# A decoder layer on eight cores: bias table shifted on chip, nine w_up units in fp16 halves, last w_down block by column halves

**Profiler page.** How to read it: one execution, slowest core, us unless ns; L and a number is a source line. 1 busy time by engine, 2 the same in 40 slices (tenths; PEclk the granted TensorE clock), 3 DMA queues, 4 the chain that set the end, 5 groups by cost and what they waited for, 6 DMA issues and landing times.

```text
span 162.6 us, 2182 instructions; the slowest of 8 cores (160.9 to 162.6 us)
## 1 busy us (share of the span) xinstructions
PE 148.4 (91%) x881; PEld 73.1 (45%) x881; DVE 62.7 (39%) x103; ACT 60.4 (37%) x91; POOL 14.3 (9%) x41
## 2 busy tenths in 40 slices
PE   6995969999999999999999989999999999996760
PEld 6993923444444446546653655333334433322110
DVE  4047689997589934894010461000000000000022
ACT  3526599696377665434102121014015620000020
POOL 5511103030005000002001010010000000000000
PEclk9999999999999999999999999999999999999996
DMA  5999999999999999999999999999999999999702
GB/s 187 212 286 325 335 333 343 333 326 271 311 347 337 325 315 343 341 322 337 343 333 341 347 324 331 343 343 320 318 292 306 322 345 316 345 346 299 253 9 65
DMA packets 9090, 49.46 MB, mean 304 GB/s; under 512 B 1023, under 2 KB 1672, under 8 KB 4472
## 3 DMA queue, kind: packets, MB, share of 16 engines
q1 hardware_dynamic: 8840, 48.79, 91.7%
q0 software_dynamic: 160, 0.40, 1.4%
q10 hardware_dynamic: 80, 0.13, 0.2%
HBM read 49.05 MB, written 0.27 MB: 303 GB/s over the span
## 4 chain that ended last, share of the span: by engine, by line
PE 48%; DMA 39%; DVE 5%; ACT 3%; issue 2%; SPq 0%; POOL 0%; POOLq 0%; DVEq 0%; ACTq 0%
DMA weights<-in_w_down_dram 34%; PE psum L783 13%; PE psum L755 11%; DMA hT<-in_w_down_dram 5%; PE psum L773 4%; PE psum L842 4%; PE psum L746 4%; PE psum L739 3%; PE psum L765 2%; PE psum L795 2%; ACT weights L416 2%; DVE weights L575 2%; DVE hT L566 2%; PE psum L815 1%; PE psum L800 1%
## 5 line engine op out<-in xcount | busy, mean ns | idle before, releaser
L977 PE MATMUL psum<-weights,aT 128*64 128x512 f32 x112 | 24.9, 595 | 1.5 <-DMA weights<-in_w_down_dram 1.5
L783 PE MATMUL psum<-weights,hT 128*128 128x512 f16 x96 | 22.3, 379 | 1.8 <-DVE weights L575 1.8
L755 PE MATMUL psum<-hT,weights 128*128 128x512 f16 x96 | 22.0, 379 | 1.7 <-DVE hT L570 1.4
L575 DVE SCALAR_TENSOR_TENSOR weights<-weights,stat 128x512 f16<-128x512 f32 (+2 forms) x17 | 19.9, 1212 | 1.9 <-ACT weights L416 1.7
L719 DVE TENSOR_TENSOR mgg<-psum,rows 128x256 f32<-128x256 f32 x1 | 0.4, 425 | 51.1 <-ACT hidden L445 51.1
L416 ACT ACTIVATE weights<-weights,stat 128x512 f16<-128x512 f32 (+2 forms) x17 | 17.6, 1089 | 6.1 <-DMA weights<-in_w_in_dram 3.3
L977 PEld LDWEIGHTS psum<-weights,aT 128*64 128x64 f32 x112 | 7.8, 137 | 17.6 <-issue 16.0
L755 PEld LDWEIGHTS psum<-hT,weights 128*128 128x128 f16 x96 | 9.2, 98 | 13.2 <-DVE hT L570 1.6
L783 PEld LDWEIGHTS psum<-weights,hT 128*128 128x128 f16 x96 | 9.3, 99 | 12.4 <-issue 2.0
L944 PE MATMUL psum<-weights,aT 128*64 128x512 f32 x64 | 14.5, 595 | 0.0
L746 PE MATMUL psum<-ident 128*128 128x128 f32 x76 | 11.6, 318 | 1.6 <-POOLq L349 1.6
(11 more groups left out here) (141 smaller groups left out, 150.0 us busy)
## 6 DMA issues: line engine op xcount, KB each, us to landing
weights<-in_w_down_dram SPq DMA_DIRECT2D x14, 1024.0 KB, 9.9
weights<-in_w_up_dram SPq DMA_DIRECT2D x12, 1024.0 KB, 22.7
weights<-in_w_in_dram SPq DMA_DIRECT2D x8, 1024.0 KB, 20.0
weights<-in_w_out_dram SPq DMA_DIRECT2D x4, 1024.0 KB, 23.0
x_tok<-in_x_dram SPq DMA_DIRECT2D x4, 512.0 KB, 7.9
hT<-in_w_up_dram SPq DMA_DIRECT2D x2, 1024.0 KB, 19.8
x_tok<-in_w_up_dram SPq DMA_DIRECT2D x2, 1024.0 KB, 20.3
hT<-in_w_down_dram SPq DMA_DIRECT2D x4, 512.0 KB, 7.8
```

Of the source, the lines that this page charges most:

```text
L575: nc.vector.scalar_tensor_tensor(out=in_split(c, part, 1), in0=place(c)[:, in_columns(part)], scalar=g_ws[:, c:c + 1], in1=in_split(c, par ...
L755: ins = nc.tensor.matmul(score_bank(p), w_uqk[:, c, w, 2 * HALF + p * P:2 * HALF + (p + 1) * P], hT[:, :, a, c, :], start=c == 0 and n == ...
L783: ins = nc.tensor.matmul(v_bank(t), hT[:, t, a, c, :], w_v[:, c, w, :], start=c == 0 and n == 0, stop=c == KC - 1 and n == 2)
L977: ins = nc.tensor.matmul(ff_bank[h * TOK:(h + 1) * TOK, :], aT[:, f, :], place(DOWN_PLACE[n])[:, at:at + HALF], start=f == 0, stop=f == NF ...
```

**Timings so far.**

| what | value |
|---|---|
| median of 3 runs | 165.82 us (165.2 to 165.9) |
| the profiled execution | 164.64 us |
| its span, slowest core | 162.6 us (cores 160.9 to 162.6) |
| granted TensorE clock, mean | 0.988 to 0.997 |
| PE busy | 148.4 us (91%) |
| DVE, ACT, POOL busy | 62.7, 60.4, 14.3 us |
| moved by DMA | 49.46 MB, mean 304 GB/s |
| chain that ended last | PE 48%, DMA 39%, DVE 5%, ACT 3% |

**Computes.**

```python
def reference(x, ...):                       # x (1, 512, 1024) float32
    h = rmsnorm(x, g_mix_pre)
    u, q, k, v = split(h @ w_in)             # w_in (1024, 2048), four parts of 512
    y_pool = rmsnorm(pool_mixer(u, w_pool, pool_scale), g_pool_out)
    y_attn = rmsnorm(moba_attention(q, k, v, rel_bias), g_attn_out)   # 8 heads of 64
    x = x + rmsnorm(concatenate([y_pool, y_attn]) @ w_out, g_mix_post)
    h = rmsnorm(x, g_mlp_pre)
    ff = square(relu(h @ w_up)) @ w_down     # w_up (1024, 4096), w_down (4096, 1024)
    return x + rmsnorm(ff, g_mlp_post)

# in moba_attention: logits = q.k / 8 + rel_bias[t5_bucket(q_pos - k_pos), head]; 32 buckets,
# all distances of 128 and more fall in the last one; causal mask; softmax over the keys
```

**Modification.** The bias table no longer goes through DRAM. TensorE writes, for each head pair and each 32 partitions, the head's row at the right multiple of 32, 223 columns wide, the same on all 32 partitions (16 matmuls); ScalarE copies it out of PSUM; then five steps shift by 16, 8, 4, 2 and 1 those partitions whose number has that bit: ScalarE keeps the rows without the bit (scale 0 or 1), VectorE adds the shifted rows of those that have it. The masks of bits are made from the identity matrix. Nine units of w_up instead of four are split; the ten new conversions stand between the softmax and the output projection in ScalarE's and VectorE's order. The last 128 rows of w_down come in two loads of 512 columns each, and TensorE waits for the second ahead of its second half.

```diff
-EARLY, N_SPLIT = 4, 4
+EARLY, N_SPLIT = 4, 9
+QUAD = 32
+SHIFTS = (16, 8, 4, 2, 1)
+SPREAD = NEAR + sum(SHIFTS)
+        def shift_views(i):
+            n = SPREAD - sum(SHIFTS[:i + 1])
+            source = (shift_a, shift_b)[i % 2]
+            to = bias[:, :, :] if i == len(SHIFTS) - 1 else (shift_b, shift_a)[i % 2][:, :, 0:n]
+            return source[:, :, 0:n], source[:, :, SHIFTS[i]:SHIFTS[i] + n], to
...
@@ sync
+                    sp.dma_start(place(s)[:, 0:D], source[0:P, :]).then_inc(w_down_in[n][0], 16)
...
+                        sp.dma_start(place(s)[:, D:D + HALF], source[P:2 * P, 0:HALF]).then_inc(w_down_in[n][1], 16)
+                        sp.dma_start(place(s)[:, D + HALF:], source[P:2 * P, HALF:]).then_inc(last_half_in, 16)
@@ gpsimd
-            pool.wait_ge(diag_copied, 1)
-            pool.dma_start(rows_dram, diag_row).then_inc(rows_out, 16)
+            pool.wait_ge(spread_copied, 1)
             link(nc.gpsimd.memset(q_blocks[:], 0.0))
...
-            for h in range(2):
-                pool.dma_start(bias[h * TOK:(h + 1) * TOK, :, :],
-                               bass.AP(rows_dram.tensor, h * SPAN,
-                                       [[1, TOK], [2 * SPAN, NPAIR], [1, NEAR]])).then_inc(bias_in, 16)
-            pool.wait_ge(bias_in, 32)
+            pool.wait_ge(bias_shifted, len(SHIFTS))
@@ scalar
+            def keep(i):
+                kept, moved, to = shift_views(i)
...
+                nc.scalar.activation(to, kept, ACT.Copy, scale=no_bit[:, i:i + 1]).then_inc(kept_ready, 1)
...
             for c in range(1, KC):
                 in_hi(c, "uqk")
                 in_hi(c, "v")
+                if c == 2:
+                    act.wait_ge(spread_mm, 1)
+                    nc.scalar.activation(shift_a, psum[:, 4:6, :]...[:, :, 0:SPREAD], ACT.Copy).then_inc(spread_copied, 1)
+            keep(0)
             for m in range(4):
                 up_hi(m)
+                keep(m + 1)
...
             probs_turned(0)
             probs_turned(1)
+            for m in range(8, 12):
+                up_hi(m)
             probs_turned(2)
             values(3)
+            for m in range(12, 16):
+                up_hi(m)
             act.wait_ge(mix_pool_mm, 1)
...
             nc.scalar.activation(y_sq, pv_bank[:, 0:HALF // 2], ACT.Square, ...).then_inc(attn_squared, 1)
+            up_hi(16)
+            up_hi(17)
             act.wait_ge(mix_ready, 1)
@@ vector
+            def shift_left(i):
+                kept, moved, to = shift_views(i)
+                dve.wait_ge(kept_ready, i + 1)
+                nc.vector.scalar_tensor_tensor(out=to, in0=moved, scalar=has_bit[:, i:i + 1], in1=to, op0=ALU.mult,
+                                               op1=ALU.add).then_inc(bias_shifted, 1)
...
-                if c == 1:
-                    dve.wait_ge(diag_mm, 1)
-                    nc.vector.tensor_copy(diag_row, bank[4][0:NHEAD, 0:SPAN]).then_inc(diag_copied, 1)
                 in_lo(c, "v")
             for m in range(4):
+                shift_left(m)
                 up_lo(m)
+            shift_left(4)
...
                                            op1=ALU.mult).then_inc(own_scaled, 1)
+            for m in range(8, 11):
+                up_lo(m)
             dve.wait_ge(pT_mm, NPAIR)
             nc.vector.tensor_copy(pT[:, NPAIR - 1, :], score_bank(NPAIR - 1)).then_inc(pT3_ready, 1)
+            up_lo(11)
...                                                        # yT_attn
+            for m in range(12, 16):
+                up_lo(m)
             mean_square(M_ATTN)
+            up_lo(16)
             dve.wait_ge(mix_mm, 1)
...                                                        # mix, x1sg, h2 parts
+            up_lo(17)
@@ tensor
-            nc.tensor.matmul(bank[4][0:NHEAD, 0:SPAN], rel_tab, onehot, start=True, stop=True).then_inc(diag_mm, 1)
+            for p in range(NPAIR):
+                for q in range(P // QUAD):
+                    head, ahead = 2 * p + q * QUAD // TOK, q * QUAD % TOK
+                    ins = nc.tensor.matmul(spread_bank(p)[q * QUAD:(q + 1) * QUAD, :],
+                                           rel_tab[:, head:head + 1].broadcast_to([BUCKETS + 1, QUAD]),
+                                           onehot[:, ahead:ahead + SPREAD], start=True, stop=True)
+            ins.then_inc(spread_mm, 1)
             keys(1)
             values(0, 1)
             values(1, 1)
-            pe.wait_ge(diag_copied, 1)
+            pe.wait_ge(spread_copied, 1)
             for c in range(2):
                 queries(c)
...
+                        if f == NF - 1 and h == 1:
+                            pe.wait_ge(last_half_in, 16)
```

More of the change, by code:

```diff
@@ L102, in hybrid_layer @@
         zeros = sb("zeros", [P, HALF // 2], F16)
-        stat = sb("stat", [P, 80])
+        stat = sb("stat", [P, 96])
         x_flat = x_tok[:, :, :].rearrange("p t n -> p (t n)")
@@ L126, in hybrid_layer @@
         gain_rows = spare[0:G_COLUMNS, 0:P]
-        onehot, diag_row = mgg[0:BUCKETS + 1, 0:SPAN], mgg[0:NHEAD, SPAN:2 * SPAN]
+        onehot = mgg[0:BUCKETS + 1, 0:SPAN]
         rel_tab = q_blocks[0:BUCKETS + 1, 0, 0:NHEAD]
@@ L139, in hybrid_layer @@
         g_ws = stat[:, 70:70 + KC]
+        has_bit, no_bit = stat[:, 80:80 + len(SHIFTS)], stat[:, 88:88 + len(SHIFTS)]
         psum = ctx.enter_context(nc.psum_tensor("psum", [P, 8, HALF], F32))
         bank = [psum[:, i, :] for i in range(8)]
-        rows_dram = nc.dram_tensor("diag_rows_dram", (NHEAD, SPAN), F32, kind="Internal").ap()
+        aT_flat = aT[:, :, :].rearrange("p f t -> p (f t)")
+        shift_a = aT_flat[:, 0:NPAIR * SPREAD].rearrange("p (b n) -> p b n", b=NPAIR)
+        shift_b = aT_flat[:, NPAIR * SPREAD:NPAIR * (2 * SPREAD - SHIFTS[0])].rearrange("p (b n) -> p b n", b=NPAIR)
         x_in = [sem(f"x_in{t}") for t in range(NT)]
@@ L149, in hybrid_layer @@
         w_down_in = [[sem(f"w_down_in{n}_{j}") for j in range(1 if n < N_DOWN - 2 else 2)] for n in range(N_DOWN)]
-        gain_in, post_in, table_in, pool_in, own_copied, rows_out, bias_in, y_stored = (
-            sem(n) for n in ("gain_in", "post_in", "table_in", "pool_in", "own_copied", "rows_out", "bias_in", "y_stored"))
+        last_half_in = sem("last_half_in")
+        gain_in, post_in, table_in, pool_in, own_copied, y_stored = (
+            sem(n) for n in ("gain_in", "post_in", "table_in", "pool_in", "own_copied", "y_stored"))
         consts, pool_step, dve_step = sem("consts"), sem("pool_step"), sem("dve_step")
@@ L158, in hybrid_layer @@
             sem(n) for n in ("in_hi_done", "in_lo_done", "uqk_used", "up_used"))
-        diag_mm, diag_copied, bias_masked = sem("diag_mm"), sem("diag_copied"), sem("bias_masked")
+        bits_ready, spread_mm, spread_copied, kept_ready, bias_shifted, bias_masked = (
+            sem(n) for n in ("bits_ready", "spread_mm", "spread_copied", "kept_ready", "bias_shifted", "bias_masked"))
         k_mm, k_ready, q_mm, q_copied, qT_mm, q_ready = (
@@ L204, in v_bank, with spread_bank @@
             return bank[6 + t % 2]
+        def shift_views(i):
[3 more added lines that the diff above has]
+            return source[:, :, 0:n], source[:, :, SHIFTS[i]:SHIFTS[i] + n], to
+        def spread_bank(p):
+            return bank[4 + p // 2][:, p % 2 * SPAN:p % 2 * SPAN + SPREAD]
         def score_bank(p):
@@ L327, in _ @@
                 else:
-                    for j in range(2):
-                        sp.dma_start(place(s)[:, j * D:(j + 1) * D], source[j * P:(j + 1) * P, :]).then_inc(w_down_in[n][j], 16)
+                    sp.dma_start(place(s)[:, 0:D], source[0:P, :]).then_inc(w_down_in[n][0], 16)
+                    if n < N_DOWN - 1:
+                        sp.dma_start(place(s)[:, D:2 * D], source[P:2 * P, :]).then_inc(w_down_in[n][1], 16)
+                    else:
+                        sp.dma_start(place(s)[:, D:D + HALF], source[P:2 * P, 0:HALF]).then_inc(w_down_in[n][1], 16)
+                        sp.dma_start(place(s)[:, D + HALF:], source[P:2 * P, HALF:]).then_inc(last_half_in, 16)
             sp.wait_ge(out_ready, 1)
@@ L370, in _ @@
                 nc.gpsimd.tensor_tensor(r_x[:, t:t + 1], shifted[:, t:t + 1], nhalf, ALU.pow).then_inc(rx_ready, 1)
-            pool.wait_ge(diag_copied, 1)
-            pool.dma_start(rows_dram, diag_row).then_inc(rows_out, 16)
+            pool.wait_ge(spread_copied, 1)
             link(nc.gpsimd.memset(q_blocks[:], 0.0))
             pool.sem_inc(consts, 1)
-            pool.wait_ge(rows_out, 16)
-            for h in range(2):
-                pool.dma_start(bias[h * TOK:(h + 1) * TOK, :, :],
-                               bass.AP(rows_dram.tensor, h * SPAN,
-                                       [[1, TOK], [2 * SPAN, NPAIR], [1, NEAR]])).then_inc(bias_in, 16)
-            pool.wait_ge(bias_in, 32)
+            pool.wait_ge(bias_shifted, len(SHIFTS))
             pool.wait_ge(row_ready, 1)
@@ L434, in probs_turned @@
```

(23 more changed lines are left out.)

**After the run.** Faster: a run takes 1.3% less time than it did.

| | before | after |
|---|---|---|
| time, median | 165.51 us (165.18 to 165.9, 4 executions) | 163.05 us (162.37 to 163.5, 4 executions) |
| ratio to before, with 95% interval | | 0.9866 (0.9831 to 0.9901) |
| profiled execution, time and span of its slowest core | 164.64 and 162.6 us | 163.17 and 161.2 us |
| span, median of the eight cores of that execution | 161.85 us | 160.45 us |
| moved by DMA | 49.46 MB | 49.06 MB |

The kernel became 2.46 us faster by the medians and 2.2 us by the ratio; by the interval, 1.6 to 2.8 us. Times disturbed by a lowered clock on part of the chip are left out everywhere, which leaves one time for the kernel with one trip put back and two for the one with plain loads; of the first, the spans of undisturbed cores in three more executions are used too.

The account below looks back on a forecast made before the run. The prediction took the DMA transfers to bound the kernel: 165.8 us less 1.6 us for the bias table's trip gave 164.2 us, with TensorE's terms cancelling inside its slack and the last block's halves adding nothing; range 162.8 to 165.9 us.

Parts of the forecast that it names:

- The stream bounds, and TensorE's time does not: Whole kernel: DMA share 1.00 from early on at 320 to 326 GB/s; TensorE savings only lengthen its wait for w_down.
- The trip was priced at 1.6 us: Bias table's way through DRAM: removing its 0.40 MB saves 1.6 us, taken between 1.2 us and 2.3 us.
- TensorE's gains and losses cancel: TensorE: five more split units save 2.1 us; spreading matmuls cost 1.5 less 0.4 us, ScalarE's conversions perhaps 1 us.
- TensorE has slack: TensorE before w_down: idle 1.46 us of 140 to 150 us, deep load queue; a few us of delay do not empty it.
- Halves of the last block: Last w_down block in two column halves: one half alone takes nearly as long; 0.1 us gained, given back by smaller packets.
- The way to the other side: ScalarE and VectorE: ten conversions and the shift chain delay TensorE over 4 us, end about 167 us; slower 0.12.

**Why the prediction held, and where its terms were off.**

The main cause of the outcome: the transfers bound this kernel, and the bias table's trip through DRAM stood in their way. Taking only this trip away, without the other two parts, made the kernel 1.84 us faster (ratio 0.9889, 0.9844 to 0.9934), where the whole change has a ratio of 0.9866 (0.9831 to 0.9901), 2.2 us; the intervals of the two overlap, so nothing more than the trip is shown to be needed. With one such trip put back into the changed kernel, its data unused, the kernel took 165.64 us, in a single undisturbed execution.

The forecast was 164.2 us, a gain of 1.6 us from 165.8 us. Measured were 163.05 us and a gain of 2.46 us from 165.51 us: the cause was the forecast one, and the gain was forecast too small.

- *The stream bounds, and TensorE's time does not.* It held. With nine split units alone TensorE waited 3.0 us for w_down on the median core instead of 1.3 us, and the time stayed (ratio 0.998, 0.9931 to 1.0029). Loads whose data nobody uses, on the other hand, lengthened the changed kernel: 1.18 MB more in gathers gave 171.8 us, though no engine stood idle for them. The Trainium skill, in "DMA: Bandwidth & Descriptors", section "Issuing engines are not separate DMA queues", says that DMAs initiated by the scalar, sync or gpsimd engine run on the same 16 DMA engines and interleave. The trace agrees: the gathers were issued by GpSimd, and the stream of weights, issued by SyncE, came down with them (the total fell to 185 GB/s between 48 and 53 us).

- *The trip was priced at 1.6 us*, between its bytes (0.40 MB at 326 GB/s, 1.2 us) and its share of the DMA engines' time (1.4% of 162.6 us, 2.3 us). This is the term that carried the sum, a choice between two prices without a reason for either, and it lies inside the 1.1 to 2.6 us measured for it. The upper of the two prices is the better kind: three times the gathers held 4.5% of the engines' span (7.7 us) and cost the median core 8.5 us and the kernel's time 8.8 us, while plain loads of the same 1.18 MB held 2.2% (3.7 us) and cost 4.2 and 5.1 us. The price by bytes is the same for both, 3.6 us. Even the price by share was too low each time. Had the prediction taken the share alone, its sum would have been 163.5 us, nearer to the 163.05 us measured; but the share itself varies, as the same trip held 1.1 to 1.4% in four kernels that make it, 1.8 to 2.3 us. The Trainium skill, in "Perfetto Trace Analysis", section "DMA Optimizations", says that "Small DMAs (< 2KB) have significant per-transfer overhead". Each gather is one transfer of 96 or 192 KB made of 768-byte pieces; read for the pieces, the sentence agrees in direction with the runs, in which the gathers cost 1.7 to 2 times as much per byte as pieces of 2 to 3 KB. The gathers also start one float further in each partition and read an 8 KB table again and again; which of the three raises the price was not separated.

- *TensorE's gains and losses cancel.* The prediction set 2.1 us saved by the split units against 1.1 us for the spreading matmuls and perhaps 1 us of delay by ScalarE's conversions. They did not cancel: TensorE gained 1.14 us up to w_down, because both losses were smaller. The sixteen spreading matmuls took 1.71 us (1.5 us forecast), which fits quarters of the array that overlap; but the matmul that they replace had taken 0.60 us, not 0.4 us, with a wait of 0.34 us behind it that is gone, so that from the matmuls of the table to the product of probabilities and values TensorE took only 0.71 us longer (24.88 to 82.73 us against 24.53 to 81.67 us). The delay by the conversions was 0.30 us, the wait inside the output projection having grown from 0.20 to 0.50 us. A split unit cost 4.08/3 = 1.36 us, as before, and the stretch from the output projection to w_down became 2.15 us shorter (92.45 to 123.49 us against 91.09 to 124.28 us). None of this moved the end, since TensorE had to wait anyway.

- *TensorE has slack.* This was read on the slowest core, where TensorE idled 1.46 us of 140 to 150 us and waited 2.6 us for w_down in all. On most cores there was less: in the same execution core 0 was busy for 10.00 of those 10 us, and the median core waited 1.3 us. With the bias part alone, five of eight cores ran their last four matmul pairs with no wait for a load, and the others waited 0.2 to 0.5 us. So the slack was used up there. With the nine split units as well, seven of eight cores wait for w_down again, up to 2.1 us. The times do not show this difference: 162.85 to 163.4 us without the other two parts, 162.37 to 163.5 us with them.

- *Halves of the last block: 0.1 us, given back.* It held: alone they gave a ratio of 1.0018 (0.9977 to 1.006). TensorE runs the two column halves side by side, so the last half alone took 1.11 us up to ScalarE, and both together had taken 1.12 us.

- *The way to the other side*, conversions that hold TensorE up by over 4 us, did not come: ScalarE was busy for 7.97 us of 80 to 90 us, TensorE still for 9.34 us.

What stays open: by the ratios the whole change gained 2.2 us and the trip alone 1.84 us. The difference lies inside both intervals, the times of the two kernels overlap, and so do the medians of their cores' spans (159.95 to 161.15 us and 160.1 to 160.45 us). Whether the split units bring a few tenths of a us, by the slack on TensorE, was not settled.

**What to carry to other kernels.**

When the DMA share is 1.00 throughout, price a transfer by the time that its queue's packets take (share times span), not by its bytes, and take even this for the low side: small strided pieces cost 1.7 to 2 times as much per byte here, although no engine stood idle for them. Idle time on ScalarE and VectorE is then a cheap place for such work: ten passes of about 1 us each, with one copy out of PSUM and the spreading matmuls, replaced the trip. And read an engine's slack on all cores, since the slowest core can be one that waits for something else.

**What the runs showed of the hardware.**

- Sixteen fp32 matmuls of 33 rows, 32 columns of the array and 223 columns of data took 1.71 us. One fp32 pair of 512 columns takes 0.89 us, so an estimate for four quarters side by side is 4 x 223/512 x 0.89 = 1.55 us.
- Plain loads of 1.18 MB beside a full stream cost the median core 4.2 us and the kernel's time 5.1 us, which is 281 and 231 GB/s for them, less than the 320 to 333 GB/s that the stream moved otherwise. The same bytes in gathers with pieces of 768 bytes cost 8.5 and 8.8 us; while they were under way the rate of the whole stream fell as low as 185 GB/s over 5 us, at a DMA share of 0.97.
- In the kernel before, a store of 8 KB to DRAM took 6.3 us from issue to landing in the full stream, and each of the two gathers 8.6 to 11.1 us. This latency did not count: the gathers were issued at 32.64 us, and GpSimd, which uses them first, started only at 50.34 us, after waiting 16.4 us for VectorE.
